# Transposes of attention weights and normalised tokens: TensorE or the DMA queue

### Which function is being tuned?

```
h    = rmsnorm(x) * (1 + scale1) + shift1                 # first norm
q, k, v, glu_in, gates = split(h @ w_in)
p    = exp(q k^T / 8 + bias - m)                          # 16 heads of 64, 4 kv heads, band of 192 keys
att  = (p / (sum p + exp(sink - m))) @ v                  # chunks of 64 queries
y_b  = pointwise(swish(layernorm(causal_dwconv31(glu(glu_in)))))
x    = x + gate1 * ((sig(g_a) * att @ w_attn_out + sig(g_b) * y_b) @ w_out)
h2   = rmsnorm(x) * (1 + scale2) + shift2                 # second norm
x    = x + gate2 * ((silu(h2 @ w_gate) * (h2 @ w_up)) @ w_down)
y    = rmsnorm_final(x)
```

### Which lines change?

The 128 x 1024 weights of a step are transposed by one DMA from `pnb` into `PTs` (three buffers now), issued on SyncE's queue between the shifts; TensorE uses the values four steps behind (`LAG`), and VectorE's copy and the PSUM bank go. The second norm's tiles of both passes, and the first norm's tiles of the second pass, are transposed by DMA into `hT`, where scale and shift are applied in place. The first norm of the first pass stays on TensorE. PSUM rings of the output, up and down products grow to eight banks.

```diff
+LAG = 4
...
-        self.PTs = [cut(47152 + 2048 * i, [2, 4, 128], BF16) for i in range(2)]
-        self.smst = cut(51248, [3, 12], F32)
+        self.PTs = [cut(b, [8, 128], BF16) for b in (47168, 49216, 108640)]
+        self.smst = cut(51264, [3, 12], F32)
...
+    def normalised_tile(self, t):
+        return self.hT[:, :, 128 * t:128 * t + 128]
...
-        def transposes(n):
-            pe.wait_ge(self.sig("pool_attn"), ("pn", s, n))
...
         def values(n):
             t, j, b = steps[n]
-            pe.wait_ge(self.sig("dve_attn"), ("pt", s, n))
+            pe.wait_ge(self.sig(f"pt_landed{n % 3}"), (s, n))
...
-        for n in range(ns + 3):
+        for n in range(ns + LAG):
             if n < ns:
                 scores(n)
             for piece in pieces[2 * n]:
                 self.pe_piece(s, *piece)
-            if n >= 3:
-                values(n - 3)
-            if 2 <= n < ns + 2:
-                transposes(n - 2)
+            if n >= LAG:
+                values(n - LAG)
...
-                ps = self.claim(self.ring(0, 5), key, self.sig("dve_out"))
+                ps = self.claim(self.ring(0, 8), key, self.sig("dve_out"))
...
-            if t >= 2:
-                transposes(t - 2)
-        self.pe_up_block(s, 0, 5)
-        self.pe_up_block(s, 1, 5)
-        transposes(7)
-        self.pe_up_block(s, 2, 5)
-        self.pe_up_block(s, 3, 5)
-        transposes(8)
...
-                if s == 0 and turn - 1 in self.norm1_turns():
-                    self.pe_norm1_tile(1, self.norm1_turns()[turn - 1])
...
-                act.wait_ge(self.sig("pe_out"), ("ht", s, t))
-                self.act_scale_shift(self.bank(("ht", s, t)).bitcast(BF16), t, 8, s, 2, 3, done, ("ht", s, t))
+                act.wait_ge(self.sig(f"ht_landed{t % 4}"), (s, t))
+                self.act_scale_shift(self.normalised_tile(t), t, 8, s, 2, 3, done, ("ht", s, t))
...
-            if t >= 2:
-                finish(t - 2)
+            if t >= 3:
+                finish(t - 3)
...
-        def evacuate(n):
-            dve.wait_ge(self.sig("pe_attn"), ("pt", s, n))
...
                 if n >= 3:
-                    pool.wait_ge(self.sig("pe_attn"), ("pt", s, n - 3))
+                    pool.wait_ge(self.sig(f"pt_landed{n % 3}"), (s, n - 3))
...
             if t >= 3:
                 sp.wait_ge(self.sig("act_norm1"), ("sq", s, t - 3))
                 sp.wait_ge(self.sig("dve_norm1"), ("xn", s, t - 3))
+                self.sp_norm1_transpose(t - 3)
             self.fetch(self.xsl[t % 3], rows, f"x_landed{t % 3}", (s, t))
...
+    def sp_norm1_transpose(self, t):
+        sp = self.sp
+        d = self.sig(f"xt_landed{t % 2}")
+        sp.wait_ge(self.sig("pe_up"), ("up", 0, 65))
+        sp.wait_ge(self.sig("dve_norm1"), ("xn", 1, t))
+        self.nc.sync.dma_start_transpose(out=self.normalised_tile(t), in_=self.normalised(1, t)).then_inc(d.sem, d.count(t, 16))
+
+    def sp_norm2(self, s):
+        sp = self.sp
+        for t in range(9):
+            d = self.sig(f"ht_landed{t % 4}")
+            sp.wait_ge(self.sig("dve_out"), ("xn", s, t))
+            self.nc.sync.dma_start_transpose(out=self.normalised_tile(t), in_=self.xnb2[t % 4]).then_inc(d.sem, d.count((s, t), 16))
...
+        for n in range(ns + LAG + 1):
+            for c in range(8):
+                if ready[c] == n - 1:
+                    self.sp_shifts(s, c)
+            if 1 <= n <= ns:
+                self.sp_transpose(s, n - 1)
+        self.sp_cache_rows(s)
+
+    def sp_transpose(self, s, n):
+        sp = self.sp
+        d = self.sig(f"pt_landed{n % 3}")
+        sp.wait_ge(self.sig("pool_attn"), ("pn", s, n))
+        if n >= 3:
+            sp.wait_ge(self.sig("pe_attn"), ("o", s, n - 3))
+        i = self.nc.sync.dma_start_transpose(out=self.PTs[n % 3], in_=self.pnb[n % 3].rearrange("p k j -> p (k j)"))
+        i.then_inc(d.sem, d.count((s, n), 16))
```

More of the change, by code:

```diff
@@ L241, in allocate @@
         self.uT = cut(92264, [8, NQ], BF16)
-        self.tokst = [cut(104552 + 1024 * i, [256], F32) for i in range(4)]
+        self.tokst = [cut(104544 + 1024 * i, [256], F32) for i in range(4)]
         self.ccb = cut(110696, [2, D], BF16)
@@ L366, in pieces_between @@
         order += [(("z", 7, 0), 512)] + [(("y", 6, bi), 8 * (512, 512, 160)[bi]) for bi in range(3)]
-        halves = 2 * (len(self.attention_steps()) + 3)
+        halves = 2 * (len(self.attention_steps()) + LAG)
         total = sum(cost for _, cost in order)
@@ L550, in scores @@
                 m.then_inc(done.sem, done.count(("s", s, n, e)))
-        def transposes(n):
-            pe.wait_ge(self.sig("pool_attn"), ("pn", s, n))
[L554 to L560, removed]
         def values(n):
             t, j, b = steps[n]
-            pe.wait_ge(self.sig("dve_attn"), ("pt", s, n))
+            pe.wait_ge(self.sig(f"pt_landed{n % 3}"), (s, n))
             if b == 0:
                 self.claim(3, ("o", s, t, j), self.sig("act_attn"))
-            pts = self.PTs[n % 2]
+            pts = self.PTs[n % 3].rearrange("p (k half) q -> p half k q", half=2)
             out = self.banks[3].rearrange("p (e a q) -> p e a q", e=2, a=4)
@@ L700, in pe_out_and_norm2 @@
         pe.wait_ge(self.sig("pool_gate"), (s, 7, 2))
[L702 to L708, removed]
         for t in range(9):
@@ L719, in pe_out_and_norm2, with pe_up_block @@
                     self.slot_used(s, f"wo{gi}", done, key)
-            if t >= 2:
-                transposes(t - 2)
-        self.pe_up_block(s, 0, 5)
-        self.pe_up_block(s, 1, 5)
-        transposes(7)
-        self.pe_up_block(s, 2, 5)
-        self.pe_up_block(s, 3, 5)
-        transposes(8)
     def pe_ffn_up(self, s):
-        for turn in range(4, 66):
-            self.pe_up_block(s, turn, 8)
+        for turn in range(66):
+            self.pe_up_block(s, turn)
             if s == 0 and self.up_order()[turn] in ((5, 1, 2), (6, 1, 2)):
                 self.pe_row(1, self.up_order()[turn][0] - 5, self.ring(0, 8))
-    def pe_up_block(self, s, turn, banks):
+    def pe_up_block(self, s, turn):
         nc, pe = self.nc, self.pe
@@ L744, in pe_up_block @@
             key = (part, s, turn)
-            ps = self.claim(self.ring(0, banks), key, self.sig(by))
+            ps = self.claim(self.ring(0, 8), key, self.sig(by))
             for kc in range(8):
@@ L755, in pe_ffn_down @@
         bank = {}
-        turn = 0
         for ch, t, kh in self.down_order():
@@ L762, in pe_ffn_down @@
             if kh == 0:
-                bank[t] = self.claim(self.ring(0, 5), key, self.sig("dve_down"))
+                bank[t] = self.claim(self.ring(0, 8), key, self.sig("dve_down"))
             for kc in range(11):
@@ L770, in pe_ffn_down @@
                 self.slot_used(s, name, done, part)
-            if kh == 1:
-                if s == 0 and turn - 1 in self.norm1_turns():
-                    self.pe_norm1_tile(1, self.norm1_turns()[turn - 1])
-                turn += 1
     def scalar_program(self):
@@ L809, in act_square, with act_scale_shift @@
         i.then_inc(done.sem, done.count(("rt",) + key))
-    def act_scale_shift(self, ps, t, last, s, A, B, done, key):
+    def act_scale_shift(self, x, t, last, s, A, B, done, key):
         nc = self.nc
@@ L814, in act_scale_shift @@
             for o0, o1, b in self.batches(s, t, last):
-                i = nc.scalar.activation(out=self.hT[:, c, 128 * t + o0:128 * t + o1], in_=ps[:, c * 128 + o0:c * 128 + o1], func=AF.Identity,
+                i = nc.scalar.activation(out=self.hT[:, c, 128 * t + o0:128 * t + o1], in_=x[:, c, o0:o1], func=AF.Identity,
                                          bias=self.modT[:, B, c, b:b + 1], scale=self.modT[:, A, c, b:b + 1])
@@ L834, in act_norm1_finish @@
             act.wait_ge(self.sig("dve_mod"), ("mod", 1, 1))
[L835 to L838, removed]
+            if s == 0:
+                act.wait_ge(self.sig("pe_norm1"), ("xt", s, t))
+                x = self.bank(("xt", s, t)).bitcast(BF16).rearrange("p (c t) -> p c t", c=8)
+            else:
+                act.wait_ge(self.sig(f"xt_landed{t % 2}"), t)
+                x = self.normalised_tile(t)
+            self.act_scale_shift(x, t, 9, s, 0, 1, done, ("xt", s, t))
     def stat_slot(self, which, s, t):
@@ L905, in act_attention_and_conv @@
         self.act_turn = 0
-        for n in range(ns + 3):
+        for n in range(ns + LAG):
             if n < ns:
                 exponent(n)
-            if n >= 3:
-                output(n - 3)
+            if n >= LAG:
+                output(n - LAG)
             for half in range(2):
@@ L1017, in act_out @@
         self.act_up_block(s, 0)
+        finish(6)
         self.act_up_block(s, 1)
-        finish(7)
         self.act_up_block(s, 2)
-        self.act_up_block(s, 3)
         finish(8)
     def act_ffn_up(self, s):
-        for turn in range(4, 66):
+        for turn in range(3, 66):
             self.act_up_block(s, turn)
```

(75 more changed lines are left out.)

### What did one profiled run look like?

How to read it: one execution, slowest core, us unless ns; L and a number is a source line. 1 busy time by engine, 2 the same in 40 slices (tenths; PEclk the granted TensorE clock), 3 DMA queues, 4 the chain that set the end, 5 groups by cost and what they waited for, 6 DMA issues and landing times.

```text
span 1373.7 us, 28181 instructions; the slowest of 8 cores (1362.9 to 1373.7 us)
## 1 busy us (share of the span) xinstructions
PE 1299.5 (95%) x10000; PEld 739.2 (54%) x10000; DVE 591.3 (43%) x1610; ACT 532.9 (39%) x1430; POOL 322.0 (23%) x435
## 2 busy tenths in 40 slices
PE   1799999999999999999999999999999989999997
PEld 1465555555664565565445655555655456666443
DVE  0355666476226422223473466655822632222125
ACT  1545667454115511113262376654621541111012
POOL 1103444210335200001221244432023510000121
PEclk9999999999999999999999999999999999999999
DMA  9916554578651433764527354547333153344223
GB/s 169 226 37 135 108 101 90 100 200 155 115 102 32 80 74 62 154 143 107 134 108 153 76 119 94 107 98 220 63 62 63 32 111 74 62 75 95 51 55 126
DMA packets 36262, 143.11 MB, mean 104 GB/s; under 512 B 7385, under 2 KB 9433, under 8 KB 26389
## 3 DMA queue, kind: packets, MB, share of 16 engines
q0 software_dynamic: 12432, 83.65, 34.3%
q1 hardware_dynamic: 23693, 57.67, 14.7%
HBM read 193.56 MB, written 11.40 MB: 149 GB/s over the span
## 4 chain that ended last, share of the span: by engine, by line
PE 85%; DMA 5%; ACT 3%; DVE 3%; issue 2%; POOL 1%; SPq 1%; POOLq 0%; DVEq 0%; ACTq 0%
PE psum_all L747 24%; PE psum_all L692 17%; PE psum_all L765 11%; PE psum_all L610 10%; PE psum_all L477 5%; DMA wsl<-wg 5%; PE psum_all L629 5%; PE psum_all L559 3%; PE psum_all L716 2%; PE psum_all L545 2%; PE psum_all L576 2%; DVE hT L1153 1%; ACT arena L805 1%; POOL arena L1650 1%; PE psum_all L484 1%
## 5 line engine op out<-in xcount | busy, mean ns | idle before, releaser
L747 PE MATMUL psum_all<-hT,wsl 128*128 128x384 bf16 x2112 | 345.3, 326 | 7.3 <-DMA wsl<-wg 3.2
L747 PEld LDWEIGHTS psum_all<-hT,wsl 128*128 128x128 bf16 x2112 | 205.8, 98 | 145.2 <-issue 10.3
L1478 DVE TENSOR_TENSOR arena<-psum_all,arena 128x384 bf16<-128x384 f32 x132 | 73.4, 557 | 261.9 <-PE psum_all L747 250.8
L765 PE MATMUL psum_all<-wsl,arena 128*128 128x512 bf16 x792 | 172.9, 379 | 0.0
L1035 ACT ACTIVATE arena<-psum_all 128x384 bf16<-128x384 f32 x132 | 64.8, 492 | 263.8 <-PE psum_all L747 260.7
L1598 POOL TENSOR_TENSOR arena<-arena 128x384 bf16<-128x384 f32 (+2 forms) x152 | 125.4, 846 | 150.4 <-DVE arena L1267 150.4
L894 ACT ACTIVATE arena<-arena 128x193 f32<-128x193 f32 x288 | 127.7, 445 | 80.6 <-DVE arena L1260 80.4
L298 POOL DMA_DIRECT2D wsl<-wg x68 | 37.5, 551 | 500.6 <-PE psum_all L747 241.8
L610 PE MATMUL psum_all<-hT,wsl 128*128 128x416 bf16 (+2 forms) x768 | 146.1, 336 | 0.0
L692 PE MATMUL psum_all<-hT,wsl 128*128 128x384 bf16 x768 | 141.3, 327 | 3.9 <-DMA wsl<-wg 1.7
L692 PE MATMUL psum_all<-arena,wsl 128*128 128x384 bf16 x768 | 141.4, 327 | 0.0
(11 more groups left out here) (119 smaller groups left out, 1364.1 us busy)
## 6 DMA issues: line engine op xcount, KB each, us to landing
wsl<-wg POOLq DMA_DIRECT2D x68, 1024.0 KB, 10.3
arena<-xp SPq DMA_DIRECT2D x34, 512.0 KB, 11.0
wsl<-wd POOLq DMA_DIRECT2D x8, 1408.0 KB, 9.9
yp<-arena SPq DMA_DIRECT2D x16, 512.0 KB, 2.7
arena<-arena SPq DMA_DIRECT2D x64, 78.2 KB, 2.4
arena<-arena SPq DMA_DIRECT2D x64, 78.2 KB, 2.2
arena<-arena SPq DMA_DIRECT2D x64, 78.1 KB, 2.8
arena<-arena SPq DMA_DIRECT2D x64, 78.1 KB, 2.2
```

The costliest lines, as they stand in the source:

```text
L747: m = nc.tensor.matmul(ps[:, 0:384], lhsT=v[:, kc, c0:c0 + 128], rhs=self.hT[:, kc, n0:n1], start=(kc == 0), stop=(kc == 7))
L765: m = nc.tensor.matmul(bank[t][:, :], lhsT=self.actT[:, 11 * kh + kc, 128 * t:128 * t + 128], rhs=v[:, kc, :], start=(kh == 0 and kc == 0) ...
L1478: i = nc.vector.tensor_tensor(out=self.actT[:, 2 * gi + fc, n0:n1], in0=self.bank(key)[:, 0:384], in1=self.sgs[turn % 2], op=ALU.mult)
```

### How fast was the old version?

| | before |
|---|---|
| time, median of 3 runs | 1377.02 us |
| profiled execution, its own time | 1375.19 us |
| its span, slowest core | 1373.7 us |
| TensorE matmuls busy | 1299.5 us (95%) |
| VectorE busy | 591.3 us (43%) |
| ScalarE busy | 532.9 us (39%) |
| GpSimd busy | 322.0 us (23%) |
| software queue's packets | 34.3% of 16 DMA engines |
| hardware queue's packets | 14.7% of 16 DMA engines |
| chain that ended last: TensorE's share | 85% |
| mean granted TensorE clock, slowest core | 0.993 |

### Faster or slower?

Run time went up by 5.4%.

The kernel takes 1451.82 us (four runs, 1450.11 to 1454.3) where it took 1376.78: the ratio is 1.0543, with a 95% interval of 1.0524 to 1.0563, so 75 us slower. The forecast was 1338 us, faster.

A forecast was written before the change was run, and what follows sets the result against it. TensorE was taken as the bound, busy 216.05 of 222.00 us in the first attention stage's window. From 1377 us, 45 saved on transposes and 6 of new norm waits added gave 1338 us, range 1318 to 1430.

The forecast's parts named there:

- 100 groups are worth 45 us on TensorE, all on the path: Attention and norms: 800 transposes leave TensorE in groups of eight, each delaying the next matmul 0.45 us, 45 us in all.
- I expect a latency that fits: Attention: one DMA transpose per 3.9 us step may land 8 to 10 us after its weights are ready, without delaying TensorE.
- 3 us of new wait on each pass: Second norm: the last tile's DMA landing delays the up projection by 3 us in each of two passes, 6 in all.
- The way to the other side: Attention: transposes one at a time take 7.9 us, 72 steps lose 4.0 each, about 1626 us; slower overall had chance 0.31.
- The milder form: DMA queues, already 0.59 busy: transposes slow shifts and weight loads, which would eat the gain; no chance of its own given.

### Why was the prediction wrong?

**Main cause.** The change made TensorE wait for 100 small-packet DMA transposes that share one issuing queue with the convolution's shifted copies, and the 16 DMA engines with those copies and with 1 MB weight loads. With nothing else moving, one lands in 3.1 us. Beside two weight loads the second norm's last two took 16.1 and 14.3 us. One of attention's, behind a block of sixteen copies, was issued 11 us after its weights were ready and landed 14.4 us after they were, and TensorE stood still for 4.16 us. TensorE's waits for attention's transposes came to 65.8 us. With the copies issued as 4 DMAs instead of 16 per channel group, and most of each weight load near a transpose left out, the changed kernel took 1351.9 us instead of 1451.8, and the kernel before, with the same edits, 1373.5: the loss of 75 us turns into a gain of 21.6.

Part of the loss came on top of the waits. After one of 5.39 us the granted clock of TensorE stood at 0.50 for some 4 us, the lower of its two levels (1.2 of 2.4 GHz), and eight matmuls that take 1.58 us at full clock took 2.96. Over the whole kernel the same 9200 matmuls were busy 1283.0 us, against 1257.2 in the changed kernel with short loads and four copies: 25.8 us that the forecast had no term for.

The Trainium skill, "DMA: Bandwidth & Descriptors", section "Queues, rings and completion order", says that each DMA engine goes round robin between its queues, a whole packet at a time. By that rule a transpose on SyncE's queue has to let packets of a load on GpSimd's queue pass, and the trace agrees: with no copies about, beside two loads that landed in 13.0 us (median) the two transposes took 16.1 and 14.3. No run varied the packets' size, so that it is this rule and not another kind of sharing is not shown.

**"100 groups are worth 45 us on TensorE, all on the path."** This held in kind, and by about half in size. Between the two kernels with short loads and four copies TensorE's busy time fell by 37 us or a few more (from 1294.5, where 45 of 10000 matmuls are missing from the record, to 1257.2), and 21.6 us of that reached the end. In place of the rest the profile shows 12.0 us of waits for attention's transposes that remain, and 6.7 us of the up products' wait for the second norm's statistics, which the kernel before did not have.

**"I expect a latency that fits."** This is the step that failed. The forecast took a landing of a few us from the 78.2 KB copy's median of 2.4 us and held it against a slack of 8 to 10 us. As a median that was right, 3.3 us, and so was the slack: in the wait of 4.16 us above, TensorE hid the other 10.3 of the 14.4 us from weights to landing. But TensorE takes the transposes in order, so each late one counts: the worst took 12.1 us to land in attention and 21.2 in the norms, and the time in SyncE's queue behind the copies, for which the forecast had no term, comes before the landing. With attention's transposes put back on TensorE the kernel took 1403.6 us instead of 1451.8, so they cost 48 us.

**"3 us of new wait on each pass" for the norms.** It was some 27 us in all: with only the norms by DMA, 1403.6 against 1376.6 us. The forecast missed that two weight loads are issued just as the last tiles are transposed. It also gave no price to the first norm of the second pass, where one transpose took 23.8 us to land and the next one's issue held the queue for 14.5 us (both in the kernel with only the norms by DMA). Holding the two loads of the second norm back cut the last tile's landing from 14.3 to 4.8 us, but then the weights came late and the kernel took 1456.4 us.

**The way to the other side.** The strongest was given as transposes that run one at a time at 7.9 us, 1626 us in all. They don't: the median lands in 3.3 us, and one uses the 16 engines for 1.33 us with nothing beside it and 1.87 on the average. The milder form, DMA queues already 0.59 busy, was the right place with, for the most part, the wrong victim. It said that transposes would slow copies and weight loads. The loads' median landing stayed, 10.2 us against 10.3, and the copies' rose a little, from between 2.2 and 2.8 us to between 2.5 and 3.9. It was mostly loads and copies that slowed transposes.

**The rivals tried on the way.** That the block of sixteen issues is the whole cause fell: four issues with the same bytes gave 1431.3 us, and the same sixteen copies issued four behind each transpose 1446.8. That the DMA engines are simply full fell too: in the changed kernel with short loads and four copies their share in attention is 0.87, above the 0.78 of the slow one, and TensorE runs on. Against 1451.8, four issues alone gave 20 us, short loads in attention alone about 25, and both 62. That fits either one alone being enough to make a transpose late: TensorE's waits for attention's transposes were 54.2 us with the loads left, 43.0 with the sixteen copies left, and 11.2 with neither. Shortening the loads beside the norms' transposes too brought another 38 us; how they divide between the two norms was not separated. Two remedies were not tried: transposes on a queue of their own, without the copies ahead of them, and more buffers with values further behind.

### What carries over to other kernels?

Before a transfer is put between two steps of the critical engine, list what else will be in flight at that moment: the slack has to cover its landing beside the largest load and behind everything issued ahead of it on its queue, not its median. A median landing and a mean share of the DMA engines say little; here attention's median was 3.3 us in the kernel that lost 75 us and 4.2 in the one that won, and the share was highest in the one that won. Count the slower matmuls behind long waits as well: here the same 9200 took 25.8 us more. And when an engine at 95% is relieved, compare both kernels with the suspected company cut in each: that tells the worth of the idea from the cost of its surroundings.

### What was unexpected?

- A transpose of 256 KB inside SBUF splits into 1056 packets and, with nothing beside it, uses 1.33 us of all 16 engines, about 197 GB/s. Yet its landing ranged from 3.0 to 23.8 us.
- The issue of a DMA is not of constant length: a transpose normally holds SyncE's queue for 1.22 us, but 10.2 us (second norm) and 11.5 us (first norm) at the worst in the changed kernel. What stands behind it on the queue can't be issued before that.
- Two causes that gave 20 and 25 us when taken away singly gave 62 together.
